# Column groups for a low-rank gate projection and row groups for state updates, in a decoder trunk on eight cores

**Profiler page.** One profiled execution on the slowest core, in us unless ns is written; L12 is line 12 of the kernel. 1 busy time (PEld: TensorE's weight loads), 2 busy tenths in 40 slices (PEclk: granted clock), 3 DMA queues, 4 the chain that ended last, 5 costly groups with the idle time before them and its releaser, 6 DMA issues.

```text
span 2702.6 us, 39516 instructions; the slowest of 8 cores (2693.8 to 2702.6 us)
## 1 busy us (share of the span) xinstructions
PE 2660.9 (98%) x15780; PEld 1376.9 (51%) x15780; DVE 1632.2 (60%) x2801; ACT 1040.5 (38%) x1725; POOL 375.1 (14%) x479
## 2 busy tenths in 40 slices
PE   5999999999999999999999999999999999999998
PEld 3455555555455555544445555555554555555445
DVE  5865566656776666676375436656669666654334
ACT  5332253534564444223132124444455544432112
POOL 1121102111111111111111110111201111001110
PEclk9999999999999999999999999999999999999999
DMA  8495537877746555575547544777956846256663
GB/s 192 54 112 66 68 56 102 132 122 123 113 69 101 72 73 73 91 87 71 71 55 87 65 61 68 93 122 103 144 95 89 121 60 82 34 67 92 104 87 94
DMA packets 409619, 241.01 MB, mean 89 GB/s; under 512 B 44958, under 2 KB 398654, under 8 KB 409404
## 3 DMA queue, kind: packets, MB, share of 16 engines
q0 software_dynamic: 365936, 181.70, 54.4%
q1 hardware_dynamic: 43212, 56.56, 6.7%
q10 hardware_dynamic: 288, 0.22, 0.0%
HBM read 392.20 MB, written 28.83 MB: 156 GB/s over the span
## 4 chain that ended last, share of the span: by engine, by line
PE 96%; DMA 2%; DVE 1%; ACT 0%; issue 0%; POOL 0%; SPq 0%; DVEq 0%; POOLq 0%
PE ps L532 96%; PE ps L536 1%; DMA fslot<-ffn_w 1%; DMA hT<-xin 1%; DVE hT L552 0%; DVE arena L556 0%; DVE arena L552 0%; DVE xT L552 0%; DMA arena<-sg_in 0%; ACT hT L540 0%; ACT rstd L540 0%; DVE hT L544 0%; SPq L573 0%; POOL arena L573 0%; DVE arena L544 0%
## 5 line engine op out<-in xcount | busy, mean ns | idle before, releaser
L532 PE MATMUL ps<-hT,fslot 128*128 128x512 bf16 (+1 forms) x7040 | 1345.1, 348 | 4.7 <-DMA fslot<-ffn_w 2.7
L532 PEld LDWEIGHTS ps<-hT,fslot 128*128 128x128 bf16 x7040 | 628.3, 98 | 655.9 <-issue 11.3
L532 PE MATMUL ps<-gb,fslot 128*128 128x512 bf16 (+1 forms) x3376 | 650.6, 348 | 1.8 <-DMA fslot<-ffn_w 1.8
L540 ACT ACTIVATE fth<-ps 128x512 f32<-128x512 f32 (+1 forms) x440 | 232.7, 532 | 855.8 <-PE ps L532 812.7
L544 DVE TENSOR_TENSOR gb<-fth,ps 128x512 bf16<-128x512 f32 (+1 forms) x440 | 265.8, 606 | 387.9 <-PE ps L532 357.7
L573 POOL DMA_DIRECT2D fslot<-ffn_w x270 | 234.8, 871 | 1731.3 <-PE ps L532 1665.5
L532 PEld LDWEIGHTS ps<-gb,fslot 128*128 128x128 bf16 x3376 | 301.9, 98 | 312.1 <-issue 3.4
L544 DVE TENSOR_TENSOR xT<-ps,xT 128x512 f32<-128x512 f32 (+1 forms) x576 | 328.1, 606 | 118.6 <-PE ps L532 118.0
L540 ACT ACTIVATE arena<-arena 128x256 bf16<-128x256 f32 (+4 forms) x445 | 218.2, 514 | 291.5 <-DVE arena L552 117.2
L540 ACT ACTIVATE arena<-ps 128x512 f32<-128x512 f32 (+7 forms) x383 | 193.6, 528 | 282.0 <-PE ps L532 245.2
L532 PE MATMUL ps<-hT,gslot 128*128 128x512 bf16 (+1 forms) x1440 | 291.4, 347 | 1.5 <-DVE hT L544 1.5
(11 more groups left out here) (64 smaller groups left out, 1208.7 us busy)
## 6 DMA issues: line engine op xcount, KB each, us to landing
fslot<-ffn_w POOLq DMA_DIRECT2D x234, 512.0 KB, 7.5
gslot<-gla_w_in POOLq DMA_DIRECT2D x32, 512.0 KB, 7.8
arena<-sg_in SPq DMA_DIRECT2D x64, 256.0 KB, 3.8
ngs<-arena SPq DMA_DIRECT2D x64, 256.0 KB, 3.7
fslot<-ffn_w POOLq DMA_DIRECT2D x36, 384.0 KB, 6.4
y<-arena SPq DMA_DIRECT2D x17, 512.0 KB, 3.3
gslot<-gla_w_in POOLq DMA_DIRECT2D x32, 256.0 KB, 5.6
gslot<-gla_w_o POOLq DMA_DIRECT2D x16, 512.0 KB, 8.1
```

The lines of the kernel that those rows point to most:

```text
L532: return self._fused(self.e.matmul(out, lhsT, rhs, start=start, stop=stop))
L540: return self._fused(self.e.activation(out, in_, func, bias=bias, scale=scale))
```

**Starting point.**

| | before |
|---|---|
| median of 3 runs | 2705.95 us |
| profiled execution, its own time | 2704.19 us |
| its span, slowest core | 2702.6 us |
| span of the 8 cores | 2693.8 to 2702.6 us |
| busy: TensorE matmul, DVE, ACT | 2660.9 (98%), 1632.2 (60%), 1040.5 us (38%) |
| TensorE in the chain that ended last | 96% |
| granted TensorE clock, mean of a core | 0.995 to 0.996 |

**Task.**

```python
# GLA mixer: u (B,T,1024)
proj = u @ w_in                       # q | k | v | r | a_low (last 16 columns)
log_a = jax.nn.log_sigmoid(a_low @ w_a2 + b_a) / 16      # w_a2 (16,512), b_a (512)
# recurrence, per head, chunked:
S_new = exp(b_last) * S + k_scaled^T @ v                 # S (128,256) for each sequence
# SwiGLU FFN
x = x + (silu(h @ w1) * (h @ w3)) @ w2
```

**Modification.**

- `alow`: the eight chunks of the contraction go to four column groups (output partitions 0, 32, 64, 96), two chunks to each, as four partial sums. The weights of a group are 32 columns wide, of which 16 are the chunk's. ACT copies all 128 partitions to AL.
- The gate matmul has 128 rows: WA holds the 16 rows of w_a2 four times, 32 partitions apart, and zeros between, so that it adds the four partial sums. The bias is no longer a row of it but the bias operand of ACT's Exp (negated once at the start).
- Eighths: a step `e` issues two matmuls, into two banks and from two different row groups; EIGHTHS is the order in which eighths are taken. Addition, scaling, store and the release of the bank have a step `ex` for each eighth.
- ORDER is another string throughout (the S stream has 96 steps where it had 64).

```diff
+EIGHTHS = (0, 2, 4, 6, 1, 3, 5, 7)
+AT_ONCE = 2
 ORDER = """   (all of it replaced)
...
         if u.smp:
             for e in range(8):
-                yield Step("e", u=u, k=e, n=8 * u.sn + e, takes=[(("e", 8 * u.sn + e), ("sa", 8 * u.sn + e + 1))],
-                           gives=[("e", 8 * u.sn + e)])
+                n = 8 * u.sn + e
+                if e % AT_ONCE == 0:
+                    yield Step("e", u=u, k=e, n=n, takes=[(("e", n + i), ("sa", n + i + 1)) for i in range(AT_ONCE)])
+                yield Step("ex", u=u, k=e, n=n, gives=[("e", n)])
...
-        AL = sb("AL", [32, HMAX], BF16)
-        WA = sb("WA", [17, 512], BF16)
-        WAL = sb("WAL", [128, 8, 16], BF16)
+        AL = sb("AL", [128, HMAX], BF16)
+        WA = sb("WA", [128, 512], BF16)
+        WAL = sb("WAL", [128, 144], BF16)
...
                 for k in range(NCH):
                     pe.wait_ge(S["apN"], at + k + 1)
-                    ins = pe.matmul(b[0:16, 0:n], WAL[:, k, :], hT[:, k, t0:t0 + n], start=(k == 0), stop=(k == NCH - 1))
+                    group = b[k % 4 * 32:k % 4 * 32 + 32, 0:n]
+                    ins = pe.matmul(group, WAL[:, 16 * k:16 * k + 32], hT[:, k, t0:t0 + n], start=(k < 4), stop=(k >= 4))
...
-                pe.matmul(b[:, 0:u.w], WA[0:17, u.h * 128:(u.h + 1) * 128],
-                          AL[0:17, HCOL[u.t]:HCOL[u.t] + u.w]).then_inc(S["g1"], 1)
+                pe.matmul(b[:, 0:u.w], WA[:, u.h * 128:(u.h + 1) * 128],
+                          AL[:, HCOL[u.t]:HCOL[u.t] + u.w]).then_inc(S["g1"], 1)
...
             def eighth(st):
-                u, q = st.u, st.k // 2
-                b, = take(st)
+                u = st.u
+                b = take(st)
                 pe.wait_ge(S["trd"], u.n + 1)
                 pe.wait_ge(S["vmd"], u.sn + 1)
-                pe.matmul(b[:, :], khs[32 * q:32 * q + 32, :],
-                          vm[32 * q:32 * q + 32, (st.k % 2) * 2:(st.k % 2) * 2 + 2, :]).then_inc(S["ef"], 1)
+                for i in range(AT_ONCE):
+                    e = EIGHTHS[st.k + i]
+                    rows = slice(32 * (e // 2), 32 * (e // 2) + 32)
+                    pe.matmul(b[i][:, :], khs[rows, :], vm[rows, (e % 2) * 2:(e % 2) * 2 + 2, :]).then_inc(S["ef"], 1)
...
-                act.activation(e1[:, 0:u.w], b[:, 0:u.w], AF.Exp, scale=-1.0).then_inc(S["ge"], 1)
+                act.activation(e1[:, 0:u.w], b[:, 0:u.w], AF.Exp, bias=vcol(V_BA, u.j * 4 + u.h), scale=-1.0).then_inc(S["ge"], 1)
...
-                pool.dma_start(WAL[:, :, :], w_in[j].rearrange("(k p) n -> p k n", p=128)[:, :, 3072:3088]).then_inc(S["w_gate"], 16)
-                pool.dma_start(WA[0:16, :], w_a2[j]).then_inc(S["w_gate"], 16)
-                pool.dma_start(WA[16:17, :], b_a[j:j + 1, :]).then_inc(S["w_gate"], 16)
+                pool.dma_start(WAL[:, 0:128].rearrange("p (k n) -> p k n", k=8), w_in[j].rearrange("(k p) n -> p k n", p=128)[:, :, 3072:3088]).then_inc(S["w_gate"], 16)
+                for group in range(4):
+                    pool.dma_start(WA[32 * group:32 * group + 16, :], w_a2[j]).then_inc(S["w_gate"], 16)
```

More of the change, by code:

```diff
@@ L33 @@
 V_GNW = 88
-NVEC = 104
+V_BA = 104
+NVEC = 112
 C_ID = 0
@@ L45 @@
 ORDER = """
[L46 to L80, removed]
@@ L81 @@
-F3 B3 F14 S F8 B F O B F3 B O F2 O F3 O F5 O2 F2 B F5 O2 F2 O F2 O F2 O F4 O B F O F O F3 O2 F2 O F
-B O F O F2 O F3 O F7 O F6 O F5 O F O3 F O F8 O F2 O6 F O F4 O F O2 F4 O F9 O2 F3 O F O F O F27 O F2
-O F5 O F O F12 O F3 O F6 O F4 O F O F7 O F2 O F2 O2 F3 O F O3 F2 O4 F O7 F3 O F2 O22
+O71 F2 O2 F O F2 O F4 O2 F O2 F2 O5 F2 O F O F O2 F O2 F O3 F O3 F O F3 O F O2 F O3 F O3 F O3 F O3
+F2 O3 F O3 F O3 F O4 F O F2 O5 F O F2 O F3 O F3 O F3 O F4 O F3 O F4 O3 F3 O F2 O F7 O2 F3 O2 F O F5
+O F O F4 O F O3 F5 O F10 O F N O F O F2 O F3 O F7 O F8 O F O F8 O F4 O F10 O F2 O F4 O F2 O F3 O F4
@@ new lines @@
+O F5 O2 F O F O F O F3 O2 F3 O F5 O F O F2 O F N O F N F N F2 O F N2 F3 N3 F4 O F N F N F3 P N2 F P
+N2 P F6 P F3 N P N2 P3 F N4 F P F P N F2 N F B F N P F P N P3 F N F3 B F N F B F2 P B P B F P3 B3 P2
+F P2 F B F3 P2 B F B P F3 P B F3 B2 F P2 F P B P B P2 F P3 B2 F P F S4 F B P B S F B F2 B P3 F2 P B2
+F S F P2 F P2 F2 P B2 S5 P B P F S F B F3 P2 B2 P2 F P B P F2 P2 F B F B2 P F2 P F B F B F P F P F B
+P2 B P F B3 P2 B F3 S2 P S2 P F B P B F S B P5 F P F P F B S F B2 F P S3 P S F S P B F P F B P F2 B
@@ new lines @@
+S F B P3 F P3 F2 B F B2 F P3 B P F B F B F B F B P2 F P F P F P3 F2 B F P B P B S F B2 P B F P2 F2 S
+B P B F B P F S F B S B F P S F P F P F P B F3 P3 B P B F B P S P B F S4 F B F S B P B S F P B P B
+P2 B F P B F N P B F P F B F3 N B F B N B N B2 F3 N B P B F P F2 B4 N B N P B P B2 F2 P B F2 P2 F B
+N P F3 S B N2 F B3 F2 P F2 S B S F B2 F2 N F B N B P B2 N F N B S B F B S2 P F3 B2 P2 F B N B F B N
+F P F4 N F P F2 P F N S F P F3 B F P2 S F P F2 P3 F2 P B P F B P F S B F P F P B2 F2 P F2 B P B F2 P
@@ new lines @@
+F4 P F P2 F P F B P B2 F P3 B P3 F3 P B2 P2 B F2 B P F B2 P2 F2 B F2 P F3 P4 F P B F P B F B F2 P F
+B F P F B P B P2 F3 P2 F P F P2 B P2 B F3 B F2 B P B P F6 B F B P3 F B P3 B F B F5 P2 S B P2 B F2 P
+B P B F P F P F2 S F P F3 P F2 B F3 P B F B F P3 F B F2 B F S F B2 F3 P2 B F P B P F B2 F P F P F P2
+B4 P F2 B F4 B2 F6 B2 F B F2 B F6 B F B F B2 F B2 O F5 B F4 B F11 B F3 B F B F O F4 O B F O F O2 F3
+O F O F O F7 O F2 O F2 O3 F7 O F O4 F4 O F2 O3 F O F3 O F4 O F2 O F O5 F4 O F2 O3 F2 O F6 O F O2 F3
@@ new lines @@
+O F3 O2 F O F O F4 O4 F3 O F2 O2 F O F O3 F5 O F O F3 O F2 O F4 O F3 O F2 O F O2 F2 O2 F O F2 O3 F
+O3 F O F2 O2 F2 O2 F2 O F O F2 O F4 O F7 O2 F2 O F3 O F O3 F O2 F O2 F N F7 O F2 O2 F O2 F2 O F O2
+F2 O2 F O F O3 F4 O F4 O F O3 F O F2 O3 F O F2 O F4 O F O F O2 F2 O2 F6 O F4 O F O F4 O F14 O F2 O
+F11 O F6 O F8 O F10 O F8 O F30 O F O F10 O F14 O F O F8 O F12 O2 F O F3 O F6 O F2 O F3 N F N2 F2 N2
+F2 N O F2 N2 O F4 N2 F N F N F P N F2 P F2 P F N P F2 P N F N2 F2 P2 F2 N F P N F2 N P N P N F2 B F2
@@ new lines @@
+N P3 F N P2 B N P F N P F N F B F B F3 P F P2 B2 F2 B P2 F P2 B2 F3 B F P2 F B F P B P4 F2 P F B F
+B3 F B F B P2 F2 P F3 S4 P F2 B P B S P F B P B P F P F B P S P2 B F3 S4 F B P F S P F P F P B P B F
+S B P2 F B P3 B F P B P B P F2 P B P B F B2 F P F5 P B P2 B P2 B4 P3 F P F P F2 B F B F P2 S2 B S3 P
+F P2 B F P2 S F2 P B P3 F3 B3 S4 P B S F P B P2 B F P S F P B F P F P B P2 B F B F P B F B F P2 B F
+P2 F P2 B F2 B P2 B3 P B P2 F P S F P B S F3 B S F2 B P2 B F B F B F P2 F3 P B P F P S4 F3 B P F P F
@@ new lines @@
+S P B F S F B P F2 S B2 S B P2 B F B3 F S B F B F2 P2 F2 N B P4 F B F2 B2 F2 P F B F N B F B N2 F2 P
+N B2 P3 N B P F B2 P F N2 F B F B P2 B F B F N2 F2 B2 P B3 F4 B F2 B N F B P F P B N3 F B P B2 F N P
+B2 F N P B F B S2 B N S2 F3 B N B S B F P F3 B F7 P F4 P2 S2 P F P F3 S F2 P3 F B F B2 F P S F2 P2 B
+P F P F B F P F P B P B P F3 P2 B F B F2 P B P F P B P F P2 F P F P F2 P F2 B P B2 P B F P B P B F2
+P B P2 B2 F P F2 B P F P F3 P F P F3 P B P F B P B F P F P F B F P B P F B F P3 F2 P B P F B F3 B F
@@ L84 @@
+P B P3 F3 B2 F P2 F2 B P F2 S P2 F B P F2 B F2 P F P S F2 B P B P F3 B P3 B S B P2 F2 P F B P F3 P F
+B P B P F B F2 P B F2 B F B P F B P B F B2 P F B F B P2 F3 B F B F3 B F B F B F B F8 B F2 B3 F B F2
+B F6 B F B F2 O F2 O F O F12 B F9 O2 F2 O F6 O F5 O2 F2 B F3 O F3 B F B F2 O F12 O F5 O2 F5 O F8 O
+F2 O F2 O F O F4 O3 F2 O F2 O F O F3 O F2 O2 F3 O2 F2 O3 F11 O F O F O2 F14 O F4 O4 F3 O F5 O F O2
+F7 O F5 O2 F5 O F12 O F2 O F4 O F2 O F O F3 O2 F O F3 O6 F2 O4 F O F2 O2 F O F2 O24
 """
@@ L617, in build_program @@
     w_a2 = din("gla_w_a2", [2, 16, 512])
-    b_a = din("gla_b_a", [2, 512])
     w_o = din("gla_w_o", [2, D, D])
@@ L902, in alow @@
                 b, = take(st)
-                pe.wait_ge(S["w_gate"], 48 * (st.l // 2 + 1))
+                pe.wait_ge(S["w_gate"], 80 * (st.l // 2 + 1))
                 at = K.mix_norm[st.l, st.t]
@@ L906, in alow @@
                     pe.wait_ge(S["apN"], at + k + 1)
-                    ins = pe.matmul(b[0:16, 0:n], WAL[:, k, :], hT[:, k, t0:t0 + n], start=(k == 0), stop=(k == NCH - 1))
+                    group = b[k % 4 * 32:k % 4 * 32 + 32, 0:n]
+                    ins = pe.matmul(group, WAL[:, 16 * k:16 * k + 32], hT[:, k, t0:t0 + n], start=(k < 4), stop=(k >= 4))
                 ins.then_inc(S["al"], 1)
             def gate(u, b):
-                pe.wait_ge(S["w_gate"], 48 * (u.j + 1))
+                pe.wait_ge(S["w_gate"], 80 * (u.j + 1))
                 pe.wait_ge(S["ald"], K.mix_norm[u.l, u.t] // 8 + 1)
-                pe.matmul(b[:, 0:u.w], WA[0:17, u.h * 128:(u.h + 1) * 128],
-                          AL[0:17, HCOL[u.t]:HCOL[u.t] + u.w]).then_inc(S["g1"], 1)
+                pe.matmul(b[:, 0:u.w], WA[:, u.h * 128:(u.h + 1) * 128],
+                          AL[:, HCOL[u.t]:HCOL[u.t] + u.w]).then_inc(S["g1"], 1)
             def g1ab(st):
@@ L1155, in alow @@
                 n = STS[st.t][1]
-                act.wait_ge(S["init"], 3)
                 act.wait_ge(S["g1"], K.al_free[st.n])
```

(55 more changed lines are left out.)

**Predicted.** TensorE was taken to bound the kernel nearly everywhere, busy 2660.9 of 2702.6 us. Projection 10, eighths 10 and gates 4 make 24 us, less 2 for new waits: 2684 us, range 2672 to 2703.

**Effect.** Change in run time: -1.0%.

| | before | changed |
|---|---|---|
| median | 2707.51 us (4 runs) | 2679.34 us (4 runs) |
| ratio to before | | 0.990, 95% interval 0.9881 to 0.9919 |
| profiled execution, its own time | 2704.19 us | 2677.05 us |
| its span, slowest core | 2702.6 us | 2675.5 us |
| span of the 8 cores | 2693.8 to 2702.6 us | 2661.8 to 2675.5 us |

What follows compares the result with a forecast made beforehand.

Steps and rivals of the forecast that it cites:

- Projection: Low-rank projection's chain of eight matmuls: 1.82 us becomes two passes plus shape changes, 1.2 us less per wide tile; sum 10 us.
- Gate matmuls: Gate matmul with 17 rows takes 0.32 us; with 128 rows the extra 0.10 us should go: 40 x 0.10 = 4 us.
- Eighths: 64 sample-state eighths, two at once in different row groups: 32 visits, 10 us less if they overlap, about 3 if not.
- New waits: Two eighths hold two PSUM banks until additions free them, and the order differs throughout: 2 us given back.
- The reversal that the prediction named: Groups don't overlap, bank or weight-load stalls take some 20 us, 7 us saved: near 2719 us, slower, though within 2%.

**Why the prediction was right, and which terms of it were not.**

The kernel got 28 us faster, from 2707.5 to 2679.3 us (ratio 0.990, interval 0.9881 to 0.9919). The main cause is that TensorE, which is busy 98% of the time, is held for 33.7 us less by three small kinds of matmul: 15.0 us by the sample-state eighths, 10.9 by the low-rank projection and 7.7 by the gate matmuls (sums of distances between starts, means of cores). On the mean of the cores 4.3 us of it are given back, largely in new waits, and 6.4 on the slower four, which set the time.

The prediction was 2684 us, within 2672 to 2703, from 24 us of freed TensorE time less 2 for new waits. The direction and the mechanism were right; of its four terms one was sized well.

- Projection, 10 us by four groups side by side: right. It measured 10.9. With the column groups alone taken back the kernel took 2693.8 us (0.9947, 0.9928 to 0.9967), and a chain of eight took 1.83 us instead of 0.55.
- Gate matmuls, 0.10 us each for too few rows, 4 us in all: the right cause, half the size. It measured 7.7. Only the time from the matmul's start to the next start was read, 0.32 us, and that part did give 4.1. The matmul ahead of it also took 0.31 instead of 0.22 us, 3.6 us in all, and this was left out. A change of shape is paid on the way in and on the way out, about 0.10 us each, and with 128 rows both are gone. The Trainium skill, "TensorEngine Tiling (Array Packing)", Key Properties, states that a change of the tiling mode drains TensorE; the trace agrees, with these two sizes.
- Eighths, 10 us by 32 visits instead of 64: too small; 15.0 us. The way in was left out again, 3.8 us of it, and the new order puts 11 of the 32 pairs right behind another pair, so that TensorE enters the shape 21 times in all and four matmuls run at once: 0.33 us for four. The diff alone doesn't show this; the new string does, and it wasn't read. With the two of a pair put in the same rows, nothing else, the kernel took 2688.8 us and the eighths 4.5 us more of TensorE: so 10.5 us are saved even by pairs that cannot overlap inside, where the prediction had about 3, since fewer visits save both changes of shape and neighbouring pairs still overlap. That such matmuls run side by side was left as an "if", though the trace of before had it: two eighths of neighbouring steps started 4 ns apart and took 0.32 us together.
- New waits, 2 us: too small; 4.3 us in the mean, 6.4 on the slower cores. On the four cores that are short the rest grew by 2.2 us, as forecast. The other four got a wait of 4.1 to 4.9 us from start to start, behind an addition on DVE that waits for the load of a state, plus 1.7 us at 1.2 GHz after it. That additions in DVE's strict order would meet the refill chain of three state buffers (store, then load, then addition) was not in the prediction; it named waits for banks. DVE waited for such loads for 1.8 to 3.4 us a core before and for 10.8 to 22.8 after.

Luck had a part in the total. The gains were 10 us too small together, and the waits 4 too small on the cores that set the time, so the sum was off by 5 to 6 us and not by 10.

The reversal that the prediction named, groups that don't overlap and an order that stalls TensorE for 20 us, did not come: with the matmuls of before in the new order the kernel took 2703.7 us (0.9983, 0.997 to 0.9995). The rest grew by 5.7 us there, and the shared visits of the pairs, 10.6 us, paid for it.

What the prediction didn't see is how much the order matters for the pairs. With pairs alone in the old order the kernel took 2707.9 us, the time of before (0.9997, 0.9985 to 1.0008), though eighths held TensorE for 10.4 us less: 8.3 us came back outside them. With the gate part alone (projection in column groups, gate matmul of 128 rows) in the old order it took 2695.0 us (0.995, 0.9933 to 0.9968), with both in the old order 2691.3 us (0.9943, 0.9914 to 0.9971). The new order is thus hardly a gain by itself but turns more of the pairs' time into a gain: some 12 us between the kernel with both parts in the old order and the changed one. Whether those come from the neighbouring pairs (5.2 us less in eighths) and from fewer waits (6.2 less in the rest, 2.0 in the projection) for reasons of the order alone, or because additions are steps of their own in it, wasn't tried apart.

**What to carry to other kernels.**

On a kernel whose TensorE is busy throughout, small matmuls are priced from start to next start, plus what the matmul ahead of them lost; a matmul with few rows or columns costs its shape changes on both sides, so batch such matmuls side by side or pad them to the full shape. Freed TensorE time is not yet saved time: here the pairs' 10.4 us brought nothing in the old order of steps, while most of the projection's and gates' gain arrived in it. So test each part in the old order before its time is counted. Where DVE takes its steps in strict order, one addition that waits for a load can stop the engine that everything hangs on, and a stop of 4 us here cost 1.7 us more than itself. And where the time goes by the slowest core, hold the long cores of one kernel against the long cores of the other.

**What the runs showed of the hardware.**

- Four matmuls of 512 columns in four column groups, or in four row groups, start 3 to 4 ns apart and hold TensorE almost like one: from the start of four in row groups to the next start it is 327 ns, where one alone has 317 (216 ns, and about 100 for the change of shape behind it). The matmul ahead of the group takes 93 to 96 ns more than usual. Eight in four column groups hold TensorE for 548 ns, one chain of eight for 1826. The Trainium skill, "TensorEngine Tiling (Array Packing)", Key Properties, says that different tiles compute in parallel; the trace agrees.
- In the kernel with pairs in the same rows a single pair starts 226 ns apart. Two pairs back to back, issued for rows a, a, b, b, start at 0, 6, 226 and 232 ns. Since equal rows are served one after the other (the single pair), the second to start should be the third issued. The Trainium skill, "TensorE: Matmul & The Clock Gate", Part 3 (The mechanism), has matmuls start and end strictly in program order. By that rule the four would need three passes, 0.75 us by an estimate from 216 ns a pass and 100 for the change of shape, and they took 0.54. The measurement decides: by these starts, a matmul for free rows passes one that waits for its rows. Which record is which matmul the trace does not name, so this rests on the distances.
- After a stop of 4.3 us the granted clock was 0.51, which is 1.2 GHz, for the next 3 us, and matmuls of 512 columns started 427 ns apart, then 216 again. The Trainium skill, "TensorE: Matmul & The Clock Gate", Part 1, has 426.7 and 215.7 ns for back-to-back matmuls at the two levels; the trace agrees.
